# Leaner routing and 2 MB weight loads in an encoder block with 64 experts

**Profile.** One profiled execution on the slowest core, in us unless ns is written; L12 is line 12 of the kernel. 1 busy time (PEld: TensorE's weight loads), 2 busy tenths in 40 slices (PEclk: granted clock), 3 DMA queues, 4 the chain that ended last, 5 costly groups with the idle time before them and its releaser, 6 DMA issues. The chain is left out here.

```text
span 1420.1 us, 17021 instructions
## 1 busy us (share of the span) xinstructions
PE 1186.0 (84%) x5606; PEld 608.1 (43%) x5606; DVE 393.9 (28%) x753; ACT 239.4 (17%) x368; POOL 161.1 (11%) x291
## 2 busy tenths in 40 slices
PE   7999999999949997888777878787787878888870
PEld 6888888888823332223222322232232223222220
DVE  6755555564731111111111111111111111111115
ACT  6433223332201111001100110011011001100111
POOL 1000000000011211111111111111111111111101
PEclk9999999999969999999999999999999999999995
DMA  8533333335289999999999999999999999999964
GB/s 295 217 102 91 89 92 100 89 103 193 84 347 403 408 406 412 411 403 414 408 411 411 415 412 418 413 418 416 415 408 413 411 405 413 409 417 412 416 275 178
DMA packets 75858, 459.86 MB, mean 324 GB/s; under 512 B 13248, under 2 KB 13248, under 8 KB 26560
## 3 DMA queue, kind: packets, MB, share of 16 engines
q1 hardware_dynamic: 70560, 451.23, 80.1%
q0 software_dynamic: 5280, 8.40, 1.8%
HBM read 453.63 MB, written 10.81 MB: 327 GB/s over the span
## 5 line engine op out<-in xcount | busy, mean ns | idle before, releaser
L670 PE MATMUL bank<-ring,arena 128*64 128x512 f32 x2048 | 500.4, 638 | 165.1 <-DMA ring<-in_w_up 163.0
L670 PEld LDWEIGHTS bank<-ring,arena 128*64 128x64 f32 x2048 | 152.7, 145 | 510.1 <-issue 306.7
L694 PE MATMUL y_ps<-ring,arena 128*64 128x512 f32 x1024 | 233.8, 598 | 3.2 <-ACT arena L830 1.0
L1109 DVE COPY arena<-bank 128x512 f32<-128x512 f32 x64 | 44.3, 692 | 684.6 <-PE bank L658 684.6
L520 PE MATMUL bank<-ring_r 128*128 128x512 f32 x640 | 200.0, 394 | 8.6 <-DVE ring_r L882 8.6
L830 ACT ACTIVATE arena<-bank 128x256 f32<-128x256 f32 x64 | 24.5, 383 | 650.2 <-PE bank L682 650.2
L520 PEld LDWEIGHTS bank<-ring_r 128*128 128x128 f32 x640 | 119.7, 189 | 32.7 <-issue 8.6
L520 PE MATMUL bank<-ring_r,arena_r 128*128 128x512 f32 x320 | 125.2, 391 | 0.0
L694 PEld LDWEIGHTS y_ps<-ring,arena 128*64 128x64 f32 x1024 | 69.3, 136 | 119.6 <-issue 115.1
L442 POOL DMA_INDIRECT y_rows<-arena,sca_idx x64 | 56.9, 889 | 547.1 <-issue 492.6
L1119 DVE COPY arena<-y_ps 64x512 f32<-64x512 f32 x64 | 44.3, 693 | 152.3 <-PE y_ps L694 152.3
(11 more groups left out here) (151 smaller groups left out, 633.5 us busy)
## 6 DMA issues: line engine op xcount, KB each, us to landing
ring<-in_w_gate SPq DMA_DIRECT2D x128, 1024.0 KB, 22.3
ring<-in_w_up SPq DMA_DIRECT2D x128, 1024.0 KB, 28.4
ring<-in_w_down SPq DMA_DIRECT2D x128, 1024.0 KB, 28.5
arena<-in_w_in SPq DMA_DIRECT2D x56, 512.0 KB, 3.6
ring<-y_rows SPq DMA_DIRECT2D x4, 1024.0 KB, 7.9
arena<-in_w_out SPq DMA_DIRECT2D x7, 512.0 KB, 3.3
ring<-in_xT SPq DMA_DIRECT2D x4, 512.0 KB, 6.8
resid<-in_x SPq DMA_DIRECT2D x1, 2048.0 KB, 7.8
```

The source lines that it names most:

```text
L670: last = pe.matmul(bank[b][k * CAP:(k + 1) * CAP, :], xs[b][:, c, :], ring[:, 3 * s + k, c * FE:(c + 1) * FE], start=(c == 0), stop=(c == ...
L694: last = pe.matmul(bank[4 + b][h * CAP:(h + 1) * CAP, :], hidT[:, c, :], ring[:, 3 * s + DOWN, c * D + h * HALF:c * D + (h + 1) * HALF], s ...
L1109: dve.tensor_copy(xs[b].rearrange("p c r -> p (c r)"), bank[6]).then_inc(xs_ready, 1)
```

**Old kernel.**

| what | value |
|---|---|
| median of three | 1423.82 us |
| the profiled execution's own time | 1421.85 us |
| its span | 1420.1 us |
| TensorE matmul busy | 1186.0 us (84%) |
| VectorE busy | 393.9 us (28%) |
| DMA packets, bytes, mean rate over the span | 75858, 459.86 MB, 324 GB/s |
| weight loads (gate, up, down) | 128 each of 1024 KB, 22.3, 28.4 and 28.5 us from issue to landing |

**Computes.**

```python
h  = rmsnorm(x, g_mix)
u, v, cb, cc, xc, ga, gb = split(h @ w_in)
y_a = spatial_gate(gelu(u), gelu(v), w_s, b_s, g_sgu)
y_b = cb * short_conv(cc * xc, w_conv)
x  = x + (sigmoid(ga) * y_a + sigmoid(gb) * y_b) @ w_out
h2 = rmsnorm(x, g_ffn)                    # 512 rows of 1024
# hierarchical routing, then 64 experts of 1024 x 512
g_logits = h2 @ w_rg;  g_idx = argmax(g_logits);  p_g = softmax(g_logits)[g_idx]
e_logits = (h2 @ w_re).reshape(T, 8, 8)[:, g_idx]
top_l, top_i = top_k(e_logits, 2);  gate = p_g * softmax(top_l)
y  = sum over the 2 experts e of a row: gate * ((silu(h2 @ w_gate[e]) * (h2 @ w_up[e])) @ w_down[e])
out = rmsnorm(x + y, g_final)
```

**Change tried.** Routing: the rows are transposed before they are normalised (`x2_transposes`). The factor `g_ffn` is multiplied into the router's weights once, and into the gathered, transposed rows (`rows_out`); the row's own factor is applied when the logits are read. The stored rows `h2` are made by ScalarE in place of VectorE. The choice of experts works on all 64 logits with those of other groups lowered by 3.0e38. The table matmuls stand ahead of the loop, the gate weights are computed once for all tiles, and the index tables need two instructions in place of six. `y_dram` holds a row's two products side by side. Loads: a unit of 2 MB is one DMA with one semaphore in place of two of 1 MB, and it is issued when the expert's last half is used; gate and up of experts 62 and 63 and down of 63 keep the halves. The order of the first loads, of the last store of `h2` and of some matmuls changes.

```diff
@@ SyncE, loads
+            sp.dma_start(wr[:, :, :], w_r).then_inc(wr_in, 16)
+            sp.dma_start(gcols[:, :, :], g_cols).then_inc(gcols_in, 16)
+            def load_unit(e, s, k):
+                w, rows = ((w_gate, NC), (w_up, NC), (w_down, NF))[k]
+                src = (w[bass.ds(e, 1)].rearrange("o (p c) f -> (o p) (c f)", c=rows)
+                       if not isinstance(e, int) else w[e].rearrange("(p c) f -> p (c f)", c=rows))
+                sp.dma_start(ring[:, 3 * s + k, :], src).then_inc(unit_in[s][k], 16)
...
-            sp.dma_start(gffn, g_ffn.partition_broadcast(P)).then_inc(gffn_in, 16)
             sp.wait_ge(m_lo_done, NJ)
             sp.dma_start(resid[:, :, :], x).then_inc(x_in, 16)
-            load_whole(1, 1, GATE)
-            for t in range(NT):
+            load_unit(1, 1, GATE)
+            def store_h2(t):
                 sp.wait_ge(h2_ready, t + 1)
                 sp.dma_start(h2_dram[t * P:(t + 1) * P, :], h2p[:, t % 2, :, :].rearrange("p c q -> p (c q)")
                              ).then_inc(h2_stored[t % 2], 16)
+            for t in range(NT - 1):
+                store_h2(t)
             sp.wait_ge(o_done, 2 * NT)
-            load_down(1, 1, 0)
-            load_down(1, 1, 1)
-            load_whole(2, 2, GATE)
+            load_unit(1, 1, DOWN)
+            load_unit(2, 2, GATE)
+            store_h2(NT - 1)
+            load_unit(2, 2, UP)
             for b in range(2):
                 sp.wait_ge(h2_stored[b], 16 * NT // 2)
             sp.wait_ge(logits, NT)
-            load_whole(1, 1, UP)
-            load_whole(2, 2, UP)
-            load_down(2, 2, 0)
-            load_down(2, 2, 1)
+            load_unit(1, 1, UP)
+            load_unit(2, 2, DOWN)
             sp.dma_start(g_fin, g_final.partition_broadcast(P)).then_inc(gf_in, 16)
             def refill_gate_up(e, s, freed):
-                for h in range(2):
-                    sp.wait_ge(gu_used[h], freed)
-                    load_gate_up(e, s, h)
+                sp.wait_ge(gu_used[1], freed)
+                load_unit(e, s, GATE)
+                load_unit(e, s, UP)
             def refill_down(e, s, freed):
-                for h in range(2):
-                    sp.wait_ge(dn_used[h], freed)
-                    load_down(e, s, h)
+                sp.wait_ge(dn_used[1], freed)
+                load_unit(e, s, DOWN)
...
+                for e in (NE - 2, NE - 1):
+                    for h in range(2):
+                        sp.wait_ge(gu_used[h], n0 + e - SLOTS + 1)
+                        for k in (GATE, UP):
+                            load_half(e, k, h, gu_half_in[e - NE + 2])
+                    refill_down(e - 1, (e - 1) % SLOTS, n0 + e - SLOTS)
+                for h in range(2):
+                    sp.wait_ge(dn_used[h], n0 + NE - SLOTS)
+                    load_half(NE - 1, DOWN, h, dn_half_in)
@@ TensorE
-            def h2_transposes(t):
-                pe.wait_ge(h2_ready, t + 1)
+            def x2_transposes(t):
                 for h in range(2):
+                    pe.wait_ge(x2_ready, 2 * t + h + 1)
...
             out_proj(0)
-            out_proj(1)
-            h2_transposes(0)
+            out_proj(1, (0,))
+            x2_transposes(0)
+            out_proj(1, (1,))
+            router_logits(0)
             out_proj(2, (0,))
-            router_logits(0)
+            x2_transposes(1)
+            prefix(0)
             out_proj(2, (1,))
-            prefix(0)
-            h2_transposes(1)
+            router_logits(1)
             out_proj(3, (0,))
-            router_logits(1)
-            h2_transposes(2)
-            out_proj(3, (1,))
+            x2_transposes(2)
             prefix(1)
+            out_proj(3, (1,), slice(0, 2))
             router_logits(2)
-            h2_transposes(3)
+            out_proj(3, (1,), slice(2, NC))
+            x2_transposes(3)
+            prefix(2)
             router_logits(3)
-            prefix(2)
             prefix(3)
+            tables(0)
@@ TensorE, gate_up(n, b, s, loads, halves=None)
                 for c in range(NC):
-                    if c % 4 == 0:
-                        pe.wait_ge(gu_in[s][c // 4], 32 * loads)
                     for k in (GATE, UP):
+                        if halves is None and c == 0:
+                            pe.wait_ge(unit_in[s][k], 16 * loads)
+                        if halves is not None and c % 4 == 0 and k == GATE:
+                            pe.wait_ge(gu_half_in[b][c // 4], 32 * halves)
@@ VectorE, route(t)
-                dve.tensor_copy(lg[:], bank[6][:, 0:NG + NE]).then_inc(logits_read, 1)
+                dve.tensor_scalar(lg[:], bank[6][:, 0:NG + NE], rst[:, t:t + 1], None, ALU.mult
+                                  ).then_inc(logits_read, 1)
...
-                link(dve.tensor_scalar(gmask[:], iota_e[:, 0:NG], gidf[:], None, ALU.is_equal))
-                link(dve.tensor_tensor(elm[:].rearrange("p (g e) -> p g e", g=NG),
-                                       lg[:, NG:NG + NE].rearrange("p (g e) -> p g e", g=NG),
-                                       gmask[:].unsqueeze(2).to_broadcast([P, NG, NE // NG]), ALU.mult))
-                link(dve.tensor_reduce(el8[:], elm[:].rearrange("p (g e) -> p e g", g=NG), AX.X, ALU.add))
-                link(dve.max(em8[:], el8[:]))
-                link(dve.max_index(ei8[:], em8[:], el8[:]))
-                link(dve.tensor_copy(eif[:], ei8[:, 0:2]))
-                link(dve.scalar_tensor_tensor(eid[:, t, :], gidf[:].to_broadcast([P, 2]), float(NE // NG), eif[:],
-                                              ALU.mult, ALU.add))
+                link(dve.tensor_scalar(elm[:], iota_g[:], gidf[:], -BIG, ALU.not_equal, ALU.mult))
+                link(dve.tensor_tensor(elm[:], elm[:], lg[:, NG:NG + NE], ALU.add))
+                link(dve.max(em8[:], elm[:]))
+                link(dve.max_index(ei8[:], em8[:], elm[:]))
+                link(dve.tensor_copy(eid[:, t, :], ei8[:, 0:2]))
...
             residual(0)
-            residual(1)
             route(0)
-            residual(2, 0)
+            residual(1, 0)
             route(1)
-            residual(3, 1)
+            residual(2, 1)
             route(2)
-            route(3, 2)
+            residual(3, 2)
+            route(3)
             rank_of(3)
...
+                dve.tensor_scalar(id_tab[:], bank[7][0:CAP, 0:NE], float(OUT_OF_RANGE), None, ALU.add
+                                  ).then_inc(tab_ready, 1)
+                dve.tensor_scalar(tok_tab[:], id_tab[:], 1, None, ALU.logical_shift_right).then_inc(tab_ready, 1)
...
             def rows_out(n, b):
                 dve.wait_ge(xT_done, n + 3)
-                dve.tensor_copy(xs[b].rearrange("p c r -> p (c r)"), bank[6]).then_inc(xs_ready, 1)
+                dve.tensor_tensor(xs[b], bank[6].rearrange("p (c r) -> p c r", c=NC),
+                                  gcols[:, 1, :].unsqueeze(2).to_broadcast([P, NC, CAP]), ALU.mult
+                                  ).then_inc(xs_ready, 1)
```

More of the change, by code:

```diff
@@ L99, in build @@
         iota_e = sb("iota_e", [P, NE])
+        iota_g = sb("iota_g", [P, NE])
+        gcols = sb("gcols", [P, 2, NC])
         iota_r = sb("iota_r", [P, CAP])
@@ L199, in build @@
         w_in_in = [sem(f"w_in_in{k}") for k in range(KINDS + 1)]
-        gu_in = [[sem(f"gu_in{s}{h}") for h in range(2)] for s in range(SLOTS)]
-        dn_in = [[sem(f"dn_in{s}{h}") for h in range(2)] for s in range(SLOTS)]
+        unit_in = [[sem(f"unit_in{s}{k}") for k in range(3)] for s in range(SLOTS)]
+        gu_half_in = [[sem(f"gu_half_in{i}{h}") for h in range(2)] for i in range(2)]
+        dn_half_in = [sem(f"dn_half_in{h}") for h in range(2)]
         consts = sem("consts")
@@ L214, in build @@
             ("par_ready", "stats", "aggr", "var_eps", "ln_rstd", "vhat_ready"))
-        m_hi_done, m_lo_done, gffn_in, logits_read = (sem(n) for n in
-            ("m_hi_done", "m_lo_done", "gffn_in", "logits_read"))
+        m_hi_done, m_lo_done, gcols_in, logits_read, wr_scaled = (sem(n) for n in
+            ("m_hi_done", "m_lo_done", "gcols_in", "logits_read", "wr_scaled"))
         conv_in, conv0, conv1, conv2, yb_done, zb_done, az_done, b_gated, a_gated, merged_done = (sem(n) for n in
@@ L266, in _, with load_half @@
                                  ).then_inc(small_in, 16)
-            sp.dma_start(wr[:, :, 0:NG], w_rg.rearrange("(p c) g -> p c g", c=NC)).then_inc(wr_in, 16)
-            sp.dma_start(wr[:, :, NG:NG + NE], w_re.rearrange("(p c) g -> p c g", c=NC)).then_inc(wr_in, 16)
-            def load_gate_up(e, s, h):
-                cs = slice(h * UNIT // 2, (h + 1) * UNIT // 2)
[L273 to L286, removed]
-                for h in range(2):
-                    cs = slice(h * UNIT // 2, (h + 1) * UNIT // 2)
-                    sp.dma_start(ring[:, 3 * s + k, cs], w[:, cs]).then_inc(gu_in[s][h], 16)
+            sp.dma_start(wr[:, :, :], w_r).then_inc(wr_in, 16)
```

(154 more changed lines are left out.)

120 lines of the change are left out of this document (39 added, 81 removed).

**Predicted.** From about 385 us on the load queue was taken to bound the kernel, so only the stream's start and rate count. 1423.8 less 4.5 (start) and 2 (rate) gave about 1417 us, 8 times in 10 between 1408 and 1422.

**Outcome.** Run time went down by 0.67%.

The changed kernel takes 1412.5 us (median of six, 1410.47 to 1413.75) against 1421.91 us for the kernel before, timed beside it (1420.94 to 1423.86). The ratio is 0.9933, with a 95% interval from 0.9923 to 0.9943: 9.4 us less. The profiled execution has a span of 1410.9 us.

A forecast was written before the change was run, and what follows sets the result against it.

The forecast's parts named there:

- The earlier and unbroken start of the loads: At the start of the weight stream: shorter routing, a closed gap and a sooner first load together save 4 to 5 us.
- The faster rate: Over some 960 us of weight stream: half as many loads save 0 to 0.6%, 2 us as the likeliest.
- half as many completions: In the load queue: half as many loads make half as many completions, the reason given for 2 us; no row priced them.
- the 3.9 us gap closes: Load stream at 415 to 420 us: the first refill issues about when the preload ends, so 3.9 us of nothing goes.
- the shorter routing: From logits copy to first gather, 13.7 us: 5 us comes off, and 1 to 2 us off what precedes it.
- may take some back: Ahead of the first gather: the wait for the last stored rows, behind 4 MB of loads, may reduce the routing gain; unsized.
- some 3 us: First refill: it waits for the whole of the first expert's gate and up instead of half, some 3 us later.
- The stream starts about 1 us sooner: Start of the weight loads, at 384.65 us before: they begin about 1 us sooner, part of the 4 to 5 us.
- The strongest rival: Whole loads delay TensorE and slots; queue dry 0.1 us per expert, 1430 us with gap kept; no own chance, slower 0.06.
- The tail: At the end of the kernel: it keeps its half loads, so nothing of the gain comes back there.

**Why the prediction was right in its range and wrong in its sum.**

The prediction was 1417 us, between 1408 and 1422 us, with faster at 0.82. Measured were 1412.5 us against 1421.9 us. Direction and range held; the two terms of the sum did not. The earlier and unbroken start of the loads was to give 4 to 5 us; with the loads taken back to 1 MB and the rest of the change kept, the kernel took 1422.2 us against 1421.3 us for the kernel before, timed beside it (ratio 1.0008, 0.9998 to 1.0017), so nothing was gained. The faster rate was to give 2 us, at most 5.8 us; the longer rows gave 10.7 us. The one term was some 5 us too high and the other some 9 us too low, and that these nearly cancelled is luck.

**The main cause of the gain is the length of the piece that one DMA packet carries.** An expert's weights are three units of 2 MB. A load of 2 MB over 128 partitions moves rows of 16 KB in one piece; two loads of 1 MB move rows of 8 KB. With each unit of the changed kernel loaded again as two loads of 1 MB, the kernel took 1422.2 us, no better than before the change (ratio 1.0008, 0.9998 to 1.0017). With one load of 2 MB and one completion, but each row in two pieces of 8 KB, it took 1422.2 us too. With pieces of 4 KB it took 1447.7 us. From the first refill to TensorE's last wait for gate and up there were 951.5 us before the change, 951.8 us and 951.7 us in the two runs at 1422.2 us, 975.4 us with pieces of 4 KB, and 941.4 us with pieces of 16 KB. In the long stretch from 600 to 1000 us the rates were 418, 413 and 402 GB/s for pieces of 16, 8 and 4 KB, all at a full DMA share. By the kernel times, each doubling of the packets cost some 7 to 9 ns for each packet added to an engine (an estimate: 10.2 us for 1496 packets, 26.7 us for 3072).

**The rate was the term that was mis-sized.** The prediction gave it 2 us and set its bound at 0.6% of the stream. From the first refill to the last expert's last weights it gave 10.1 us of 951.5 us, 1.1%. The prediction also named the wrong reason, half as many completions. The run with one load but pieces of 8 KB has half the completions and no gain. The Trainium skill, page "DMA: Bandwidth & Descriptors", section "Anatomy of one DMA — SWDGE (gpsimd) path", calls the write of the semaphore on trn2 essentially free; these loads come from SyncE's queue and not from GpSimd's, but the two runs at 1422.2 us agree with it. The Trainium skill, same page, section "Bandwidth", has the rule to batch to 1 MiB or more for at least 75% of peak. Here that rule was kept on both sides, and at a fixed load of 2 MB the time still moved from 1412.5 to 1447.7 us with the length of the piece.

**The step that failed is "the 3.9 us gap closes".** The prediction had the shorter routing bring the first gather forward by about 5 us, the refill of the first slot meet the end of the first loads, and 4 to 5 us come from that. The routing did get shorter: the index tables were ready 5.55 us sooner, 2.13 us of it ahead of the last logits and 3.42 us behind them, where 1 to 2 us and (up to the gather) 5 us were foreseen. Then 2.90 us were lost, because the gather also waits for the stored rows. Their store is issued 4.8 us later than before (389.05 us against 384.28 us; ScalarE now makes the rows) and stands behind 4 MB of loads (8.4 us from issue to landing, 2.9 us before). It landed at 397.45 us, 1.76 us after the tables, and GpSimd's index copy came 2.01 us after that. So the copy followed the table by 3.77 us in place of 0.87 us. The gather and what follows up to the first matmul took another 0.67 us more. Of 5.55 us, 1.98 us reached the first expert. And since the refill now waits for the whole of its gate and up (9.18 us from the first matmul) and not for half (6.48 us), 2.70 us went there: the refill came 0.72 us later than before. The idle time of the DMA engines ahead of the refill grew from 4.0 to 5.6 us (summed over windows of 2 us from 414 to 422 us). The prediction named both takers, the store at "may take some back" and the whole unit at "some 3 us", but did not see that together they ate all of the gain.

Two runs check both takers. With 1 MB loads and halves asked for as soon as the first half is used, the kernel took 1418.8 us against 1422.2 us for whole units: the refill went out 3.3 us sooner, so asking for whole units costs 3.4 us, and what is left of the routing (with TensorE still waiting for whole units) is 0.17% below the kernel before. With the store put in front of the loads, the gather's index copy came 2.9 us and the refill 3.1 us sooner and the hole ahead of the refill vanished, but the kernel took 1414.0 us, since the first loads then started at 389.5 us and not at 382.4 us: they stood in the queue behind the store, and the store behind the last rows.

A part of the time up to the refill in both kernels is TensorE's clock. In the changed kernel the granted clock was 0.50 (1.2 GHz) from 392 to 414 us, where TensorE was busy for 6.2 of 22 us, and 1.00 from 416 us; in the kernel before it was 0.50 up to 418 us. The first expert's 32 gate and up matmuls took 9.14 us in the changed kernel, where the last expert's 16 take 3.65 us at a clock of 1.00.

**"The stream starts about 1 us sooner" gave nothing either.** It started 2.25 us sooner (382.40 us against 384.65 us), but the slots it fills are finite. When these loads end before the first refill goes out, as they did in both kernels, an earlier start only lengthens the wait at the end.

**The strongest rival did not come.** It was that whole loads let TensorE start each expert late, so that slots come free too late and the queue runs dry. The queue did not run dry: the DMA share was 1.01 from 440 to 1340 us. TensorE's idle time before gate and up fell from 165.1 to 114.9 us, but its busy time there rose from 500.4 to 555.3 us, so this is no gain by itself. The tail kept its length as foreseen, 15.2 us before and 15.4 us after from the last weights to the last scatter.

The sum, as the runs have it, in ratios to the kernel before: the long rows 0.75% (10.7 us), what is left of the routing 0.17% (2.4 us), and asking for whole units 0.25% the other way (3.6 us): 9.5 us, where 9.4 us were measured. This agreement proves nothing: the three are differences between the same four kernels (before, changed, 1 MB loads, 1 MB loads with half requests), so they add up whatever they are. That whole units cost as much with 2 MB loads as with 1 MB loads is assumed; the half requests were run with 1 MB loads only. What the routing would bring with an early store and an early start of the loads together was not tried.

**What to carry to other kernels.**

Where a queue of loads bounds a stretch and its DMA share is already full, count the bytes in one contiguous piece and not the loads: from 8 to 16 KB took 1.1% off the stretch (951.7 to 941.4 us) and 0.7% off the kernel here, with loads of 2 MB on both sides. A shorter chain ahead of such a stream pays only at the event that keeps the stream unbroken (here the first refill); follow it up to there, through every second condition of the same wait. A store that something waits for lands late behind megabytes of loads in one queue (8.4 us in place of 2.9 us); but putting it in front holds back the loads for as long as its data are not ready, and here that took the whole gain back.

**What was unexpected of the hardware.**

Two loads of 1 MB to 64 partitions each ran at 217 GB/s in place of 418 GB/s, with all 16 DMA engines counted as busy; the kernel took 2294 us. The Trainium skill, page "SBUF — State Buffer", section "Door 1: The DMA port swizzle", says that partitions 0 to 63 reach 8 of 16 ports, as do 64 to 127, and gives about 218 GB/s for 0 to 63; the trace agrees at 217 GB/s. Two such loads one behind the other in a queue did not fill each other's half. So a busy share of 1 does not mean that the engines move what they could.

Longer pieces make others wait. The indirect gathers took a median of 5.8 us to land before the change, 5.9 us with one load in pieces of 8 KB, and 6.9 us with pieces of 16 KB in the same stretch, 600 to 1000 us. The first line is of the run with pieces of 8 KB, the second of the changed kernel:

```profile
arena<-h_rows,gat_idx POOLq DMA_INDIRECT x26, 5.9
```

```profile
arena<-h_rows,gat_idx POOLq DMA_INDIRECT x26, 6.9
```
